# Output gates of a hybrid decoder layer: folded into the weights, or multiplied in at the evacuation

### What does this kernel compute?

```python
mod = silu(c) @ w_ada + b_ada                    # one row of 6 x 1024 per sequence
sh1, sc1, g1, sh2, sc2, g2 = split(mod, 6)       # parts 0 to 5
h = x * (1 + sc1) + sh1
q, k, v, z = split(h @ w_in)                     # 4 heads, two maps each
mixed = concat(rms_norm(diff_attention(q, k, v)), spatial_gating(gelu(z))) @ w_out
x = layer_norm(ALPHA * x + (1 + g1) * mixed)
h = x * (1 + sc2) + sh2
f = (silu(h @ w_gate) * (h @ w_up)) @ w_down
x = layer_norm(ALPHA * x + (1 + g2) * f)
```

### What was edited?

Parts 0 and 1 alone are computed at the start; part 5 joins parts 2, 3 and 4 in the K/V pass, now 32 chunks. The scaled copies are gone: w_out and w_down are cast as they are, DRAM to DRAM, during attention, with two casts per head instead of one. Before the FFN pass the rows 1 + g1 and 1 + g2 are spread over the 128 partitions, with diagonal matrices and a matmul by ones. In stages A and DN each PSUM bank is multiplied by its gate row in place, before the residual is added. The second buffer of transposed activations goes, to make room for the gate rows.

```diff
-        for part in (0, 1, 5):
+        for part in (0, 1):
...
-                if sc_i < 30:
-                    scale_chunk(sc_i)
-                    sc_i += 1
-            for _ in range(2):
-                if md_i < 24:
+                if md_i < 32:
                     mod_step(2 + md_i // 8, md_i % 8, q="pool")
...
-        deferred_casts = [(key, dst, src, k) for k in range(8) for (key, dst, src) in (("wg_b", wg_b, w_gate), ("wu_b", wu_b, w_up))]
+        deferred_casts = [("wo_b", wo_b, w_out, k) for k in range(8)] + \
+                         [(key, dst, src, k) for k in range(8) for (key, dst, src) in (("wg_b", wg_b, w_gate), ("wu_b", wu_b, w_up))] + \
+                         [("wd_b", wd_b, w_down, k) for k in range(22)]
...
                 hooks.setdefault(5, []).append(issue_cast)
+                hooks.setdefault(7, []).append(issue_cast)
...
+        dg = sgbuf2.rearrange("p (k n) -> p k n", k=8)
+        for gi, (colv, Gt) in enumerate(((g1c, G1t), (g2c, G2t))):
+            def mkd(e, colv=colv):
+                r = None
+                for kc in range(8):
+                    r = e.tensor_scalar(out=dg[:, kc, :], in0=ident[:, :], scalar1=colv[:, kc:kc + 1], scalar2=None, op0=ALU.mult)
+                return r
+            S.op("dve", mkd, reads=["ident", "cols"], writes=["dg"])
+            for half in range(2):
+                bk = half
+                def mmg(e, half=half, bk=bk):
+                    r = None
+                    for k in range(4):
+                        r = e.matmul(out=ps[bk][:, k * 128:(k + 1) * 128], lhsT=ones_t[:, :], rhs=dg[:, half * 4 + k, :], start=True, stop=True)
+                    return r
+                S.op("pe", mmg, reads=["dg", "ones_t"], writes=["B%d" % bk])
+                S.op("dve", lambda e, Gt=Gt, half=half, bk=bk: e.tensor_copy(out=Gt[:, half * 512:(half + 1) * 512], in_=ps[bk][:, :]),
+                     reads=["B%d" % bk], writes=["Gt%d" % gi])
+        S.op("dve", lambda e: e.memset(sgbuf2, 0.0), reads=["dg"], writes=["dg", ("sg", 0), ("sg", 1)])
...
-        hTs = [(hT, "hT"), (hT2, "hT2")]
+        hTs = [(hT, "hT"), (hT, "hT")]
...
+                    S.op("dve", lambda e, dh=dh, bk=bk: e.tensor_tensor(out=ps[bk][:, :], in0=ps[bk][:, :],
+                                                                        in1=G1t[:, dh * 512:(dh + 1) * 512], op=ALU.mult),
+                         reads=["B%d" % bk, "Gt0"], writes=["B%d" % bk])
                     S.op("dve", lambda e, dh=dh, bk=bk, buf=buf: e.scalar_tensor_tensor(
...
+                    S.op("dve", lambda e, dh=dh, bk=bk: e.tensor_tensor(out=ps[bk][:, :], in0=ps[bk][:, :],
+                                                                        in1=G2t[:, dh * 512:(dh + 1) * 512], op=ALU.mult),
+                         reads=["B%d" % bk, "Gt1"], writes=["B%d" % bk])
```

More of the change, by code:

```diff
@@ L229, in build_nc @@
         L1G, L1B, L2G, L2B = [arena[:, cb + 2048 * i:cb + 2048 * (i + 1)].bitcast(F32) for i in range(4)]
-        hT2 = arena[:, cb + 8192:cb + 12288].rearrange("p (k n) -> p k n", k=8)
+        G1t = arena[:, cb + 8192:cb + 10240].bitcast(F32)
+        G2t = arena[:, cb + 10240:cb + 12288].bitcast(F32)
         sgbuf2 = arena[:, cb + 12288:cb + 14336].bitcast(F32)
@@ L366, in mod_finish @@
                      reads=["B%d" % bk], writes=["acc"])
-            if part in (2, 5):
-                S.op("dve", lambda e, gi=part // 3: e.tensor_copy(out=Grow[gi], in_=modrow), reads=["acc"], writes=["Grow%d" % (part // 3)])
             for half in range(2):
@@ L396, in load_w @@
             wk = wkeys[id(src)]
-            if wk in ("wo_b", "wd_b"):
-                rd = [(wk, kc) for kc in range(k0, k0 + nk)]
-            elif wk == "wi_b":
+            if wk == "wi_b":
                 rd = [(wk, n0 // 512)]
@@ L519, in build_nc @@
                          reads=["B%d" % bk], writes=[("V", kb)])
-        while sc_i < 30:
-            scale_chunk(sc_i)
-            sc_i += 1
         S.barrier()
```

### What did one profiled run look like?

The page is one execution under the profiler, slowest core; times in us unless marked ns, Lnnn a source line. Parts: engine busy times, 40 slices in busy tenths (PEclk is TensorE's granted clock), DMA queues, the critical chain, the costliest instruction groups (busy, mean ns, idle before and its releaser), DMA issues.

```text
span 3612.8 us, 52133 instructions; the slowest of 8 cores (3564.1 to 3612.8 us)
## 1 busy us (share of the span) xinstructions
PE 2867.6 (79%) x19468; PEld 1503.8 (42%) x19468; DVE 1042.4 (29%) x1968; ACT 1622.6 (45%) x1757; POOL 395.8 (11%) x480
## 2 busy tenths in 40 slices
PE   0377787888888888887878887578989989899895
PEld 0233443444444444444444444333433434344342
DVE  2233322101110021021222334433434343343433
ACT  0011211788788878878787777411212112121110
POOL 1232320100110020020100121200000000000000
PEclk9988887899999999999999999789999999999998
DMA  5565542100010010010100010234545454454542
GB/s 130 174 183 173 181 143 85 32 9 14 29 39 9 9 56 17 9 56 17 36 21 24 24 48 25 83 128 125 162 133 172 155 163 159 138 172 149 156 148 82
DMA packets 227725, 331.28 MB, mean 92 GB/s; under 512 B 8595, under 2 KB 193683, under 8 KB 226966
## 3 DMA queue, kind: packets, MB, share of 16 engines
q1 hardware_dynamic: 201462, 241.41, 21.1%
q0 software_dynamic: 26016, 86.53, 8.5%
HBM read 320.05 MB, written 41.42 MB: 100 GB/s over the span
## 4 chain that ended last, share of the span: by engine, by line
PE 56%; ACT 20%; DVE 8%; issue 7%; DMA 6%; POOL 2%; ACTq 1%; SPq 0%; DVEq 0%; POOLq 0%
PE pst L451 20%; ACT hT L678 17%; PE pst L691 10%; PE pst L889 9%; PE pst L673 6%; PE pst L460 4%; DMA scrA<-w_down 3%; PE pst L427 2%; PE pst L553 2%; PE pst L624 2%; DMA scrA<-w_ada 1%; DVE hT L438 1%; ACT hT L434 1%; PE pst L839 1%; POOL scrA L477 1%
## 5 line engine op out<-in xcount | busy, mean ns | idle before, releaser
L678 ACT ACTIVATE hT<-pst,small 128x1024 bf16<-128x1024 f32 (+3 forms) x1024 | 1056.9, 1072 | 211.9 <-PE pst L673 175.7
L691 PE MATMUL pst<-arena,hT 128*128 128x129 bf16 x8832 | 693.0, 221 | 284.5 <-ACT hT L678 250.8
L691 PEld LDWEIGHTS pst<-arena,hT 128*128 128x128 bf16 x8832 | 526.9, 97 | 741.9 <-issue 733.1
L710 DVE COPY scrA<-pst 128x387 f32<-128x387 f32 x32 | 17.9, 560 | 1094.1 <-PE pst L691 1094.1
L673 PE MATMUL pst<-scrA,KT 128*128 128x512 bf16 x1024 | 311.0, 388 | 6.9 <-ACT wraw L561 6.9
L673 PE MATMUL pst<-wraw,KT 128*128 128x512 bf16 x1024 | 301.5, 379 | 0.0
L434 ACT ACTIVATE hT<-pst,cols 128x512 bf16<-128x512 f32 x136 | 100.5, 782 | 394.6 <-PE pst L427 394.6
L451 PE MATMUL pst<-hT,wraw 128*128 128x512 bf16 x1024 | 244.7, 398 | 17.6 <-DVE hT L438 17.5
L869 ACT ACTIVATE arena<-pst 128x512 f32<-128x512 f32 x176 | 101.4, 592 | 344.8 <-PE pst L451 304.4
L427 PE MATMUL pst<-ident,xt_all 128*128 128x128 f32 x896 | 150.8, 318 | 110.4 <-DVE hT L438 41.5
L871 DVE TENSOR_TENSOR arena<-pst,arena 128x512 bf16<-128x512 f32 x176 | 118.9, 688 | 317.0 <-PE pst L451 317.0
(11 more groups left out here) (145 smaller groups left out, 2885.6 us busy)
## 6 DMA issues: line engine op xcount, KB each, us to landing
xt_all<-xs SPq DMA_DIRECT2D x96, 512.0 KB, 6.1
scrA<-wg_b SPq DMA_DIRECT2D x24, 1024.0 KB, 5.6
scrA<-wu_b SPq DMA_DIRECT2D x24, 1024.0 KB, 5.5
scrA<-wd_b SPq DMA_DIRECT2D x17, 1024.0 KB, 6.6
xt_all<-wi_b SPq DMA_DIRECT2D x16, 1024.0 KB, 7.2
wraw<-wu_b SPq DMA_DIRECT2D x16, 1024.0 KB, 5.5
wraw<-wg_b SPq DMA_DIRECT2D x16, 1024.0 KB, 7.2
wraw<-wd_b SPq DMA_DIRECT2D x15, 1024.0 KB, 7.7
```

The source lines that it names most:

```text
L678: S.op("act", lambda e: e.activation(out=PT2[pti][:, :, c0:512], in_=S2[sb][:, :, c0:512], func=AF.Exp, bias=bias, scale=0.125), reads=S2K ...
L691: r = e.matmul(out=o, lhsT=PT2[pti][:, m, tb * 128:(tb + 1) * 128], rhs=Vt[:, kb, h, 0:129], start=(kb == 0 and (m * 4 + tb) % 3 == 0), st ...
```

### How fast was the old version?

| | |
|---|---|
| measured time | 3622.91 us (3617.87 to 3627.95, 2 runs) |
| profiled execution | 3614.37 us |
| span of the profile (slowest core) | 3612.8 us |
| busy PE / ACT / DVE / POOL | 79% / 45% / 29% / 11% |
| HBM read / written | 320.05 MB / 41.42 MB |

### Did it help?

The edit cost 1.2% of the run time.

The changed kernel is 1.2% slower: the ratio to the kernel before is 1.012, 95% interval 1.008 to 1.0161, which is some 43 us on a median of 3612 us. The median of the changed kernel's twelve executions is 3661.04 us. The changed kernel's profiled execution has a span of 3646.9 us on core 4, the slowest.

The account below looks back on a forecast made before the run. The prediction took the kernel as three parts with different limits, the change acting on two: VectorE's waits at the start and in the FFN pass, ScalarE pacing attention. 3622.9 - 27 + 48 gave about 3644 us, range 3612 to 3672.

Parts of the forecast that it names:

- The multiplies of the output projection: FFN pass, TensorE waiting for two banks: six multiplies of 0.76 us per slot, eight slots, +37 us.
- The multiplies of the down projection: FFN pass: mostly hidden under 39.6 us of matmuls, leaving some 0.8 us a slot, +6 us.
- The rows of gates: Before the first FFN slot: building the two gate rows, partly under the first loads, +5 us.
- The start: Modulation at the start and K/V pass: 29 us and 14 us off, about 16 us added, together -27 us.
- the third part of the modulation: Before the K/V pass: this part leaves VectorE's chain of waits, where it ran from 99.0 to 128.0 us, 29 us off.
- the scaled copies that leave GpSimd's queue: First five K/V positions: VectorE no longer waits for chunks behind these copies, 174 us becomes 160 us, 14 us off.
- the part that is done later: K/V pass: a fourth interleaved modulation part costs about 16 us, from a surplus of 30 us for two.
- the term for the first loads: Start of the K/V pass: some 20 us for the first loads, within the 160 us estimated for five positions.
- The seven positions of the K/V pass: Positions with two finished modulation parts, 302.8 to 505.3 us: 28.9 us each, against 24.6 us for a position without.
- its way to end not slower: K/V pass freed entirely of VectorE's waits: 50 us back against 45 lost, 3615 us; no chance of its own given.

### Why was the prediction right in direction and half off in size?

**The forecast.** 3644 us, 21 us over the time before, as -27 us from the start and the K/V pass, 0 from attention, +48 us from the FFN pass. Measured: 1.012 times the kernel before (1.008 to 1.0161), about +43 us; the median of 3661 us lies inside the range of 3612 to 3672, 11 us under its upper end. The main cause of the slowdown is the two multiplies on VectorE that now stand between each output bank and its evacuation: with both left out and all else of the change in place, the ratio fell from 1.012 to 0.9991 (0.994 to 1.0041) and the FFN pass from 1318.6 to 1268.3 us (1267.2 before the change).

**The multiplies of the output projection: mechanism and size held.** TensorE fills two banks in turn here and waits until VectorE, busy with a layer norm, has emptied them; the forecast put six multiplies of 0.76 us each, with the hand-over, on that chain per slot of 512 tokens: 4.6 us, 37 us in eight slots. The multiply took 694 ns and the stage went from 29.1 to 33.4 us a slot, 4.3 us; over all slots from 242.9 to 277.5 us (medians of the cores), +35. With this multiply alone left out, the stage was 29.1 us again and the kernel at 1.0049 (1.0023 to 1.0076). The Trainium skill's page "VectorE: DVE Perf Modes" (the section on the TRN2 errata) gives 691 ns for a float32 tensor_tensor addition of 512 columns; the multiply here, with an operand and its result in PSUM, took 694.

**The multiplies of the down projection: right, with one thing missed.** They were to hide under 39.6 us of matmuls and leave 0.8 us a slot, 6 us in all. The transposes behind them went from 7.3-7.5 to 8.1-8.4 us and came back when this multiply was left out; with the 2.6 us behind the last matmul that makes 8 us. Not in the sum was the clock: the matmuls of the down projection rose from 311.5 to 320.4 us (medians), and they took 320.2 us with their own multiplies gone, but 314.8 with those of the output projection gone. So 6 of these 9 us come from the multiplies of the output projection, whose longer waits leave TensorE at its lower clock level (granted 0.77 instead of 0.87 over the output projection of one slot) when the down projection begins: the first 32 matmuls take 7.07 us at the higher level and up to 9.95 otherwise. Before the change 23 of 56 down projections took 38.0 us, the least there is; after it none did. Some 2 us stay even with both multiplies gone (313.6 us).

**The rows of gates: 5 us forecast, none measured.** Before the change TensorE waits 18 to 24 us for the first weights of the output projection. After it, the rows are made in that time and 5 to 11 us of the wait are left; attention and this piece together took 1693.6 us before and 1693.9 after.

**The start: the step that failed.** The forecast took 29 us off for the third part of the modulation and 14 for the scaled copies that leave GpSimd's queue, and added 16 for the part that is done later: -27 us. These three came about in the main. The part was worth 24 us (the first loads are issued at 98.2 us instead of 122.0, medians; 27.6 us on the core that the forecast was read from). The first two positions of the K/V pass fell from 66 to 49 us together. The position in which the fourth part is finished grew from 23 to 39 us, 16 us. What failed is the term for the first loads, put at some 20 us, hardly more than before: from their issue to the first transpose it took 33.5 us instead of 16.4, and 17 us were lost at once. The scaled copies, which wait for their data and for a multiply between two transfers, had held GpSimd's queue back; without them it sends its cast of w_in and four chunks of w_ada together with the weights and the x tile that TensorE is waiting for. On one core it moved 3.15 MB beside their 4.19 MB, instead of 1.03. With the casts alone sent two positions later the wait was 22.7 us, and with no chunk for the first position either 19.2 us; the last 3 us are not explained. All of the K/V pass behind its first transpose took 4.5 us less than before (483.5 against 487.9 us), the shorter positions and the longer one together. In sum -24 + 17 - 4.5, or -11 us instead of -27. That is 16 of the 22 us by which the sum fell short of the measured 43. The FFN pass gave 3 more: 8 us over the forecast without the rows of gates (51 against 43), about the surplus of the down projection, less the 5 us that the rows did not take. The last few lie within the interval.

**Two of its numbers.** The seven positions of the K/V pass that the forecast put at 28.9 us each were read between different points of a position; from first transpose to first transpose they take 207.4 us on the same core (296.9 to 504.3 us), 29.6 each, which makes some 17.5 us for one part and not 16. And its way to end not slower, 50 us back against 45 lost, makes 3618 us and not 3615. Neither changes the outcome.

**What stays open.** How much the total would gain from a quiet start is not settled: the attention pass began 13 us sooner with the casts sent later and 7 more without the chunks, but the ratios (1.0097 and 1.0116, each with 0.0030 to 0.0035 to either side) don't resolve it.

### What carries over to other kernels?

Here TensorE stood behind two PSUM banks that VectorE, working in program order, empties between long chains of other work, and each operation added in front of the evacuation was paid in full (4.3 us a slot for six of 0.69 us), though VectorE was 31% busy over the whole kernel. In such a place, count how many of them lie between the first and the last bank. As many multiplies behind the long run of matmuls on eight banks cost 8 us in all, against 35. And when slow work is taken off a queue, look at what the queue will send in its place, and into whose loads: here that cost 17 us.

### What did the runs show of the hardware that was not expected?

All cores run the same K/V pass, yet before the change they begin attention anywhere from 611 to 651 us. Up to 11 us of that are there at the first transpose (134.3 to 145.5 us); the rest goes with TensorE's granted clock. Core 4 and core 2 of the changed kernel, which reach attention at 632.7 and 602.7 us, in windows of 200 us (the clock is the third column from the end):

```profile
150.00:350.00 200.00, 156.09 (x658) 79.88 (x671) 62.85 (x78) 37.90 (x55) 16.77 (x32) 0.80 0.40 115
350.00:550.00 200.00, 161.37 (x690) 82.86 (x701) 61.40 (x76) 39.09 (x57) 7.92 (x15) 0.81 0.34 117
```

```profile
150.00:350.00 200.00, 151.60 (x720) 81.05 (x733) 69.19 (x86) 42.05 (x61) 17.81 (x34) 0.91 0.42 127
350.00:550.00 200.00, 154.03 (x701) 80.06 (x714) 65.02 (x81) 39.07 (x57) 7.36 (x14) 0.87 0.30 106
```

From the first transpose to attention these two took 499.9 and 473.9 us, and in the changed kernel the order of the eight cores by this time is their order by granted clock. Whether the lower clock makes the pass longer or longer waits lower the clock is not shown. The time of the kernel is that of its slowest core, so a gain of 10 us at the start can vanish behind a core whose clock stood at 0.8 in that execution. That is why the stages, read core by core, settled here what ratios with intervals of 0.3 to 0.7% to either side could not.
